# One encoder layer on eight cores: the opening loads in halves, sums and turns moved along TensorE's program, and the expert search split in two

## What was changed

- **Opening.** `x` tile 0 and weight tile 0 are loaded as halves, in the order x, w, x, w. The x tile comes with the 16 columns of norm 1's gain in front of it (`x_first`), into `work` and not into the ring, and the small load of the gain is gone. ScalarE and VectorE treat each half as it lands. 2 warm-up matmuls in place of 26.
- **Squares.** `squares(i - 1)` and `add_squares(i - 1)` stand behind the features of tile i. `sum_squares` is moved from step 3 of tile 3 to step 2 of the gate tile. The root of norm 1 stands behind `split(M_GK[0])`. The four loads of the gate tables on GpSimd's queue also wait for the first low features.
- **Fillers.** `scores(3)` goes from behind the second `aq0` tile to behind the last `gr1` tile (two tiles ahead). `turn_heads(1)` goes from step 5 to 7 of its tile, `pair_b(0)` from 3 to 5, `pair_c(0)` from 10 to 12.
- **Sums of probabilities.** GpSimd adds for pairs 0, 3, 5, 6 only; pairs 1, 2, 4 (and 7, as before) take six matmuls with ones in place of two.
- **Route.** The sum across halves for norm 2 goes behind the first sub-key product; its inverse and root go behind the first eight experts. The search is `best_eight` and `next_eight`: the best eight of each half give 8 x 8 sums, whose eight largest are the eight largest of all; then the rest as before.
- **End.** VectorE multiplies by the final gain before the root is there; then VectorE scales half 0 and ScalarE half 1, and ScalarE's queue stores half 1.

```diff
-WARM_UP = 26
+WARM_UP = 2
+POOL_SUMS = (0, 3, 5, 6)
...
@@ sync
-            for n in range(FIRST_GATHER):
+            for i in range(2):
+                c, w = slice(FIRST_HALF * i, FIRST_HALF + D // 2 * i), slice(D // 2 * i, D // 2 * (i + 1))
+                sp.dma_start(x_first_t[:, c], x_first[:, c]).then_inc(s_first_x[i], 16)
+                sp.dma_start(buffer(0)[:, w], weights[0, :, w]).then_inc(s_first_w[i], 16)
+            for n in range(1, FIRST_GATHER):
...
@@ gpsimd
+            pool.wait_ge(s_act_lo, QUARTER)
             pool.wait_ge(s_x_square, 2)
...
-            for a in range(PAIRS - 1):
+            for n, a in enumerate(POOL_SUMS):
...
@@ scalar
+            for n in range(2):
+                eng.wait_ge(s_first_x[n], 16)
+                for i in (2 * n, 2 * n + 1):
+                    features_hi(i)
+                eng.wait_ge(s_first_w[n], 16)
+                for i in (2 * n, 2 * n + 1):
+                    c = slice(BLOCK * i, BLOCK * (i + 1))
+                    nc.scalar.copy(w_hi[:, 0, c], buffer(0)[:, c]).then_inc(s_first_hi, 1)
+            eng.dma_start(const[:, :], table).then_inc(s_table, 16)
             for i in range(1, XT):
                 split(i)
                 landed(eng, turn_of_features(i))
                 for k in range(QUARTER * i, QUARTER * (i + 1)):
                     features_hi(k)
-                squares(i)
+                squares(i - 1)
             split(M_GATE)
+            squares(LAST)
+            split(M_GK[0])
             root(r_all[:, :], s_inverse, 1, s_rms)
-            split(M_GK[0])
...
+            eng.wait_ge(s_f_rms, 1)
+            eng.wait_ge(s_gained, 2)
+            nc.scalar.activation(x_out[:, BLOCK:2 * BLOCK], x_out[:, BLOCK:2 * BLOCK], ACT.Copy, scale=r_f).then_inc(s_final_2, 1)
+            eng.wait_ge(s_final_2, 1)
+            eng.dma_start(out[:, BLOCK:2 * BLOCK], x_out[:, BLOCK:2 * BLOCK]).then_inc(s_out, 16)
@@ tensor
-                if m == LAST and k == LAST:
+                if m == M_GATE and k == 2:
                     sum_squares()
...
-                elif m == M_AK[1] and k == 5:
+                elif m == M_AK[1] and k == 7:
                     turn_heads(1)
-                    if m == M_AK[a + 1] and k == (7 if a else 3):
+                    if m == M_AK[a + 1] and k == (7 if a else 5):
                         pair_b(a)
-                    if m == M_AK[a + 1] and k == (14 if a else 10):
+                    if m == M_AK[a + 1] and k == (14 if a else 12):
                         pair_c(a)
...
-                elif m == M_AQ0[1]:
+                elif m == M_GR1[3]:
                     scores(3)
...
-                if a < PAIRS - 1:
-                    pe.wait_ge(s_prob_sum, a + 1)
+                if a in POOL_SUMS:
+                    pe.wait_ge(s_prob_sum, POOL_SUMS.index(a) + 1)
...
-                if m == M_Q + 1:
-                    pe.wait_ge(s_h_square, 2)
-                    across_halves(ss, s_square_folded)
...
                         last.then_inc(s_key_scores, 1)
+                        if b == 0:
+                            pe.wait_ge(s_h_square, 2)
+                            across_halves(ss, s_square_folded)
@@ vector
+            def best_eight(searches):
+                found = []
+                for values, cut, best, where in searches:
+                    apart()
+                    found.append(link.mark(nc.vector.max(best[:, 0:EIGHT], values)))
+                for (values, cut, best, where), n in zip(searches, found):
+                    link.after(n)
+                    apart()
+                    last = link.mark(nc.vector.max_index(where[:, 0:EIGHT], best[:, 0:EIGHT], values))
+                link.after(last)
...
@@ route(b)
-                sixteen(*((tk_in[:, c], tk_cut[:, c], val[:, c], idx[:, c]) for c in range(2)))
+                best_eight(searches)
+                link.mark(nc.vector.tensor_copy(idx_f[:, :, 0:EIGHT], idx[:, :, 0:EIGHT]))
+                few = pair_cut[:, 0:EIGHT * EIGHT]
...
+                link(nc.vector.max(top[:, 0:EIGHT], few))
+                link(nc.vector.max_index(place[:, 0:EIGHT], top[:, 0:EIGHT], few))
+                expert_ids(b, 0)
+                if b == 0:
+                    dve.wait_ge(s_square_folded, 1)
+                    inverse(psum[:, 4, BLOCK - 1:BLOCK], D, r2, s_n2_inverse)
+                next_eight(searches)
...
             rest(M_GATE)
+            add_squares(LAST)
+            rest(M_GK[0])
             dve.wait_ge(s_r_sums, 1)
...
-            rest(M_GK[0])
```

More of the change, by code:

```diff
@@ L74 @@
 SPLIT = sorted([M_GATE, *M_GK, *M_AK, *M_AB, *M_XT, *M_AV[0], *M_AV[1]])
-LOADS = ([("x", 0), ("w", 0)] + [(what, i) for i in range(1, XT) for what in ("w", "x")]
+LOADS = ([("w", 0)] + [(what, i) for i in range(1, XT) for what in ("w", "x")]
          + [("w", m) for m in range(XT, NTILES)])
 ALONE = len(M_AK)
+POOL_SUMS = (0, 3, 5, 6)
 AB_BANKS = (6, 7, 5, 4)
@@ L426, in _ @@
             sp.dma_start(gain_row, gain_f).then_inc(s_gain_f, 16)
-            for i in range(2):
-                sp.wait_ge(s_final, i + 1)
-                sp.dma_start(out[:, BLOCK * i:BLOCK * (i + 1)], x_out[:, BLOCK * i:BLOCK * (i + 1)]).then_inc(s_out, 16)
+            sp.wait_ge(s_final, 1)
+            sp.dma_start(out[:, 0:BLOCK], x_out[:, 0:BLOCK]).then_inc(s_out, 16)
             sp.wait_ge(s_out, 32)
@@ L1329, in route @@
                 dve.wait_ge(s_key_taken, b + 1)
-                sixteen(*((tk_in[:, c], tk_cut[:, c], val[:, c], idx[:, c]) for c in range(2)))
+                searches = [(tk_in[:, c], tk_cut[:, c], val[:, c], idx[:, c]) for c in range(2)]
+                best_eight(searches)
+                link.mark(nc.vector.tensor_copy(idx_f[:, :, 0:EIGHT], idx[:, :, 0:EIGHT]))
+                few = pair_cut[:, 0:EIGHT * EIGHT]
+                link(nc.vector.tensor_tensor(few.rearrange("p (a b) -> p a b", b=EIGHT), val[:, 0, 0:EIGHT].unsqueeze(2).broadcast_to([P, EIGHT, EIGHT]),
+                                             val[:, 1, 0:EIGHT].unsqueeze(1).broadcast_to([P, EIGHT, EIGHT]), ALU.add))
@@ L1348, in route @@
+                link(nc.vector.match_replace(pair_cut, top[:, 0:EIGHT], pair_sum, LOW))
+                apart()
+                link(nc.vector.max(top[:, EIGHT:TOPK], pair_cut))
+                apart()
+                link(nc.vector.max_index(place[:, EIGHT:TOPK], top[:, EIGHT:TOPK], pair_cut))
+                expert_ids(b, 1)
                 if b == 0:
@@ L1586, in _ @@
                                         across(weight[:, c16], OWN), ALU.mult).then_inc(s_spread, 1)
+            dve.wait_ge(s_gain_rows, 2)
+            for i in range(2):
+                c = slice(BLOCK * i, BLOCK * (i + 1))
+                dve.wait_ge(s_x2_square, i + 1)
+                nc.vector.tensor_tensor(x_out[:, c], psum[:, H_BANKS[i]], gain_f_t[:, c], ALU.mult).then_inc(s_gained, 1)
             dve.wait_ge(s_x2_folded, 1)
```

136 lines of the change are left out of this document (57 added, 79 removed).

## The program it belongs to

```
h   = x + W_out [ GLA(n1(x)) ++ DilatedAttention(n1(x)) ]     n1, n2: RMS norms with a gain
x'  = h + PEER(n2(h))
out = RMSNorm(x')

PEER(x): q = x W_q, 8 heads of 2 x 128
         s = q . sub_keys            128 scores for each half of a head
         sc, si = top_k(s, 16)       in each half
         cand = sc[half 0] + sc[half 1]         16 x 16 sums
         top_sc, top_ci = top_k(cand, 16)
         expert = si[0][top_ci // 16] * 128 + si[1][top_ci % 16]
         gates = softmax(top_sc)
         out = sum_k gates_k * gelu(x . expert_u[expert_k]) * expert_v[expert_k]
```

## Where the time went without the edit

| | |
|---|---|
| time, median of 3 runs | 778.55 us (778.29 to 779.13) |
| profiled execution, its own time | 782.16 us |
| its span, slowest core (core 4) | 780.3 us |
| spans of the cores 0 to 7 | 777.7, 775.1, 775.9, 779.3, 780.3, 778.1, 776.9, 775.5 us |
| TensorE, VectorE, ScalarE, GpSimd busy | 74%, 46%, 18%, 26% |
| moved by DMA | 231.84 MB, mean 297 GB/s |

### One profiled run, no edit

One profiled execution on the slowest core, in us unless ns is written; L12 is line 12 of the kernel. 1 busy time (PEld: TensorE's weight loads), 2 busy tenths in 40 slices (PEclk: granted clock), 3 DMA queues, 4 the chain that ended last, 5 costly groups with the idle time before them and its releaser, 6 DMA issues.

```text
span 780.3 us, 6838 instructions; the slowest of 8 cores (775.1 to 780.3 us)
## 1 busy us (share of the span) xinstructions
PE 579.0 (74%) x2678; PEld 312.5 (40%) x2678; DVE 360.6 (46%) x606; ACT 141.0 (18%) x186; POOL 200.8 (26%) x171
## 2 busy tenths in 40 slices
PE   7999999999999999999820455556555555566665
PEld 6885665787786769644310111111111111111111
DVE  4965575353123442365799873343334343333100
ACT  5835463321133211012110100000000000000100
POOL 0110011000000000002638375444444344444000
PEclk8999999999999999999965765556566556555899
DMA  8997666978786679996999999999999999999995
GB/s 255 329 335 249 206 195 205 311 250 280 247 275 214 212 223 325 335 333 227 304 341 340 336 331 332 336 337 343 326 330 343 336 338 336 325 337 343 336 320 209
DMA packets 32722, 231.84 MB, mean 297 GB/s; under 512 B 3937, under 2 KB 4081, under 8 KB 4785
## 3 DMA queue, kind: packets, MB, share of 16 engines
q0 software_dynamic: 19152, 137.37, 52.4%
q1 hardware_dynamic: 13106, 93.86, 37.0%
q10 hardware_dynamic: 432, 0.17, 0.1%
HBM read 230.86 MB, written 0.52 MB: 297 GB/s over the span
## 4 chain that ended last, share of the span: by engine, by line
PE 47%; another core or an unknown queue 17%; DVE 15%; DMA 12%; issue 4%; POOL 2%; ACT 2%; DVEq 0%; POOLq 0%; ACTq 0%
PE psum L775 7%; DMA late<-peer_u,vbuf 6%; DMA ring_more<-peer_v,vbuf 5%; PE psum L1140 5%; DVE ring L1577 4%; DVE late L1577 4%; PE psum L747 3%; PE psum L797 3%; PE psum L748 3%; PE psum L749 3%; PE psum L715 3%; PE psum L717 3%; PE psum L716 3%; PE psum L786 2%
## 5 line engine op out<-in xcount | busy, mean ns | idle before, releaser
L1140 PE MATMUL psum<-ring,late 128*64 128x512 f32 x328 | 126.4, 916 | 130.4 <-DMA ring<-peer_v,vbuf 87.4
L1140 PEld LDWEIGHTS psum<-ring,late 128*64 128x64 f32 x328 | 27.4, 186 | 230.4 <-DMA ring<-peer_v,vbuf 140.5
L472 POOL DMA_INDIRECT ring<-peer_v,vbuf x41 | 72.6, 1772 | 103.8 <-PE psum L1140 70.4
L1577 DVE SCALAR_TENSOR_TENSOR late<-late 128x2048 f32<-128x2048 f32 x27 | 61.7, 2290 | 73.7 <-DMA late<-peer_u,vbuf 73.7
L1577 DVE SCALAR_TENSOR_TENSOR ring<-ring,late 128x2048 f32<-128x2048 f32 x23 | 52.5, 2290 | 58.4 <-DMA ring<-peer_u,vbuf 58.4
L1161 DVE TENSOR_TENSOR w_parts<-ring,w_parts 128x2048 fp32r<-128x2048 f32 x23 | 52.7, 2292 | 56.9 <-ACT w_parts L484 56.8
L1140 PE MATMUL psum<-ring_more,late 128*64 128x512 f32 x112 | 43.7, 928 | 30.2 <-DMA ring_more<-peer_v,vbuf 30.2
L681 ACT ACTIVATE vbuf<-vbuf 128x16 f32<-128x16 f32 x4 | 0.9, 216 | 301.7 <-DVE late L1577 275.9
L484 ACT CAST w_parts<-ring 128x2048 fp32r<-128x2048 f32 x24 | 45.6, 1900 | 42.9 <-PE psum L732 17.7
L715 PE MATMUL psum<-act,w_parts 128*128 128x512 f32 (+1 forms) x128 | 49.2, 384 | 0.0
L1577 DVE SCALAR_TENSOR_TENSOR ring_more<-ring_more,late 128x2048 f32<-128x2048 f32 x14 | 31.9, 2290 | 31.7 <-DMA ring_more<-peer_u,vbuf 31.7
(11 more groups left out here) (244 smaller groups left out, 921.0 us busy)
## 6 DMA issues: line engine op xcount, KB each, us to landing
ring<-weights SPq DMA_DIRECT2D x69, 1024.0 KB, 10.8
late<-weights SPq DMA_DIRECT2D x7, 1024.0 KB, 12.7
ring<-x_t SPq DMA_DIRECT2D x4, 1024.0 KB, 19.3
ring<-x_tok SPq DMA_DIRECT2D x4, 1024.0 KB, 9.1
ring_more<-weights SPq DMA_DIRECT2D x4, 1024.0 KB, 17.7
ring<-gate_w SPq DMA_DIRECT2D x1, 1024.0 KB, 32.9
late<-sub_keys POOLq DMA_DIRECT2D x1, 1024.0 KB, 11.7
ring<-peer_v,vbuf POOLq DMA_INDIRECT x41, 51.6
```

Source lines behind the costliest of these rows:

```text
L472: pool.indirect_dma_start(buffer(n), None, peer_u if what == "u" else peer_v, bass.IndirectOffsetOnAxis(experts[:, r:r + 1], 0)).then_inc( ...
L1140: last = nc.tensor.matmul(psum[OWN * e:OWN * (e + 1), H_BANKS[i]], spread[:, b % 2, k], v_rows[:, BLOCK * c:BLOCK * (c + 1)], start=False, ...
L1577: nc.vector.scalar_tensor_tensor(out=row, in0=row, scalar=1.0, in1=n2, op0=ALU.mult, op1=ALU.mult, accum_out=dots[:, r:r + 1]).then_inc(s_ ...
```

## Timing with the edit

Change in run time: -1.1%.

The changed kernel takes 770.1 us (median of 4 runs, 769.1 to 770.24), the kernel before 778.42 on the same chip (778.17 to 779.13). The ratio is 0.9889, with a 95% interval of 0.9872 to 0.9906: 8.3 us less. The forecast was 768.0 with a range of 764.5 to 772.0. So the sign and the range held, and the change gave 2.1 us less than forecast.

What follows compares the result with a forecast made beforehand. TensorE's chain to about 345 us, then a DMA-bound gather block of fixed length that shifts with its start. Core 3's terms sum to 9.75; slowest core 780.3 to 769.6; 10.6 off the 778.55 median gives 768.0 us, range 764.5 to 772.0.

Steps and rivals of the forecast that it cites:

- The opening, −2.6: First tiles up to the gate tile: halves start the first matmul earlier; 2.6 us gained, bounds 0.9 and 4.0.
- that load keeps its place in the queue, behind the same bytes: Opening: the load of x tile 1 lands no later than before, letting tile 1 start at 20.4 us.
- scores(3), −1.6: TensorE's 1.6 us wait for VectorE behind scores(3) goes on all cores; core 4 gains 3.1 with its clock.
- Pairs and turns, −1.9: TensorE's waits for GpSimd's sums, pair_b(0) and turn_heads(1) go, less added matmuls: 1.9 us, bounds 1.3 and 2.6.
- Route, −3.0: Ahead of the first gather: sum across halves leaves the path, searches go or narrow; 3.0 us, bounds 2.2 and 3.4.
- an empty window that grows: Sign against the forecast: the empty window before the first gather's data grows by what the route gains.
- End, −0.65: Output halves at the end: ScalarE does half 1 beside VectorE; 0.65 us gained, bounds 0.3 and 1.0.
- Rival 2: The opening gives nothing, since halves land later or tile 1 waits for its load: 770.7 us, chance 0.08.
- rivals 4 and 5: 4: route's gain swallowed, first gather's data no earlier, 771.0, chance 0.05. 5: edits together do nothing, 778.5, chance 0.03.
- Rival 3: No new pause at the gate tile: 766.6 to 767.0 us, chance 0.08.
- Rival 1: The new 1.0 us pause at the gate tile drops the slowest core's clock: price 1.5 us, 769.6, chance 0.14.
- Rival 6: Slower: with 2 warm-up matmuls the clock stays low far into the opening, 794 us, chance 0.04.

Runs made afterwards that it cites:

- the second: Second set of runs, in which the changed kernel was run again against the kernel before on one chip: 1.52% less (1.38 to 1.66).
- second profile: The kernel before, unchanged, run once more for another profile: its one undisturbed execution took 784.0 us, with 409.45 us from first gather to end.

## Review

### Why the prediction was right or wrong

**What bounds the kernel: right.** The parts add up within their intervals, each earlier point of the chain moves the first gather, and the stretch from there to the end is 409 to 411 us in every kernel, with the one exception of the first profile.

**The opening, −2.6: the term that was mis-sized.** On core 4 the end is right, the last gate matmul at 55.24 in place of 57.58, −2.3, but not each step on the way. Tile 0 began at 10.22, later than the 9.5 that the prediction allowed, and some 14 of its matmuls took 0.43 and not 12, so tile 1 began at 21.40 and not at 20.4. This cost nothing, as VectorE's path was the longer one, but it left a wait of 0.3 at `sum_squares` and not 1.0. And the prediction's own terms for that path give 43.5 + 2.6 = 46.1, not 47.2: the 1.1 between them isn't written down. The trace has it as VectorE's wait of 1.19 for ScalarE's squares of tile 3 (at 44.52 above), which in turn wait 2.68 for the addition that `own_x` holds up.

The mean over the cores was −1.1. The terms were worked out for a core whose first tile came late. Cores 1, 2, 5 and 7 of the kernel before had `x` tile 1 at 17.8 to 18.4 us and gained from −0.3 to 0.7, since `x` tile 1 starts 0.7 us later after the change than before (19.32 for 18.65, mean of the cores). It is so in the other sets too: 18.96 with the opening alone against 17.92 and 18.07 with the route and the end alone, and 19.03 against 17.99 in the second. The step "that load keeps its place in the queue, behind the same bytes" is the one that failed. What delays the load is open, and it isn't the table. While the halves come, core 4 gets 135 and 158 GB/s (4 to 8 us, DMA share 0.97 and 0.94) where it got 252 and 235 (1.15 and 0.80); from 10 to 14 us it gets 408 and 414 after 324 and 340, so it is level again before `x` tile 1 lands. The size differs by set as well: in the first and second the opening brought the last gate matmul forward by 2.1 to 2.3 us in the mean, close to the forecast.

**scores(3), −1.6: right in the wait, too small in sum.** The 1.6 are gone. With scores(3) put back, in a set with 0.81 at times, the pause cost 3.6 to 4.2 us in the mean of the cores. With the result the clock behind it was the 1.7 us of cores 4 and 5 alone.

**Pairs and turns, −1.9: right as far as a remainder tells.** The stretch from the gate to the copy fell by 4.37. Less 1.6 for scores(3), 0.5 for the sum across halves, and 0.4 for the clock of two of eight cores (2 x 1.7 / 8), that leaves 1.9. The 0.5 is the prediction's own; with the 0.9 of the route-alone kernel it would be 1.5, also within the bounds.

**Route, −3.0: right.** 2.41 from the copy to the first gather and 0.5 to 0.9 for the sum across halves, 2.9 to 3.3; 3.1 in the time alone. The sign of being wrong, an empty window that grows, didn't come: on core 4 it shrank from about 4 to about 2 us. So only those 2 us are left there for a still earlier first gather, by these rows.

**End, −0.65: too large.** 0.45 on core 4, 0.3 in the mean, at the lower bound. The instructions got shorter by 0.7 as forecast, but the stretch behind them longer by 0.2 on core 4; before, half 0 could be stored while half 1 was computed, which the sum left out. That this is the reason is argued, not shown.

**The sum: where the 2.1 us are.** With means of the eight cores, 1.1 + 4.4 + 2.4 + 0.3 = 8.2 for a measured 8.3; with one profile of each kernel, so close an agreement is partly luck. The prediction had 10.7 for the slowest core. Of the difference 1.5 is the opening and 0.4 the end; the waits and the clock of the middle gave 0.3 more than the terms for a core that keeps its clock; and the last 0.9 is the step from core 3's 9.75 to the slowest core's 10.7, in which core 4's clock loss was counted in full. In the medians' executions the slowest core need not have had either. The profiled execution stood 3.6 us above the median, and I took this offset as the same after. It wasn't: the profiled execution after is at its median (770.09 and 770.1). Part of the offset was the gather stage, 413.55 in place of 409.45 later. This step failed: differences of one execution's slowest core were carried over to the median. The range held all the same, because it was wider than the 2.1 us that this cost.

**Rivals.** Rival 2 fell, as the opening alone gave 1.9 us, and rivals 4 and 5 with the route's 3.1. Rival 3 (no pause at the gate) didn't occur with the result; in the sets with a clock of 0.81 in the opening there is no pause. Rival 1 needed a lower clock behind the new pause; the profile after has none on any core from there up to 345 us. Rival 6 fell: TensorE's slow matmuls ended at 16.6 us, within tile 0, and 26 warm-up matmuls change nothing.

### What to carry to other kernels

Before an end-to-end number is worked out from one profile, cut the span at points that all cores pass and take the means: a term read on the slowest core holds for that core, and the slowest core of the next run is another one. A pause of 1.6 us on TensorE can cost as much again in clock, so take out pauses in the dense part first. An engine that is made faster in front of a load only waits longer for it: look at when the load lands before reordering what comes behind.

### What was unexpected of the hardware

The granted clock has a level of 0.81 that comes and goes. From 20 to 350 us the kernel before lost 8.1 us in its second profile, some 0.6 of it at 0.50, and 0.4 in the first, all of that at 0.50 (means of the cores). It comes for two neighbouring cores at a time, or for two such pairs together. With it the kernel before took 782.6 to 787.2 us where it took 778.4 without it up to 350 us, and the same change was worth 1.52% and 1.11%. That the clock makes this difference is read from the profiles and wasn't tried by itself.
